# Dealing the stick-breaking turns whole behind the slots of a chunked scan

## The diff under test

After a slot, the number of quarters drawn so far was the rounded-down share of all 528 quarters; now it is four times the rounded-down share of the 132 turns. The first two slots draw none in either. What each quarter does, and all waits, stay as they were.

```diff
@@ program @@
             for n in range(CHUNKS + 1):
                 for _ in lap(n):
                     k += 1
-                    due = max(0, k - SB_START) * quarters // (slots - SB_START)
+                    due = max(0, k - SB_START) * (quarters // 4) // (slots - SB_START) * 4
                     for _ in range(due - given):
                         next(sticks)
                     given = due
```

## The program it belongs to

```python
# group A: generalized delta-rule scan over time
sa = einsum('bhvk,bhk->bhv', S, -kk_t)
S  = S * w_t + sa[..., None] * (kk_t * a_t) + v_t[..., None] * k_t
y  = einsum('bhvk,bhk->bhv', S, r_t)
# group B: stick-breaking attention, strictly causal
z = (q @ k.T) / sqrt(64)
log_beta = log_sigmoid(z)
log_1m = where(mask, log_beta - z, 0)
A = where(mask, exp(log_beta + reverse_cumsum(log_1m) - log_1m), 0)
o = A @ v
# after both
h += rmsnorm(concat(A, B) @ w_out)
h += rmsnorm(relu(rmsnorm(h) @ w_up)**2 @ w_down)
```

## Where the time went without the edit

| what | before |
|---|---|
| median of 3 runs | 1544.0 us (1537.9 to 1544.14) |
| the profiled execution | 1545.22 us, span 1543.5 us |
| TensorE matmuls busy | 1470.6 us (95%) |
| VectorE busy | 1050.4 us (68%) |
| ScalarE busy | 806.7 us (52%) |
| GpSimd busy | 297.9 us (19%) |
| granted TensorE clock, mean | 0.985 of full |

### Its profile

The page is one execution under the profiler, slowest core; times in us unless marked ns, Lnnn a source line. Parts: engine busy times, 40 slices in busy tenths (PEclk is TensorE's granted clock), DMA queues, the critical chain, the costliest instruction groups (busy, mean ns, idle before and its releaser), DMA issues. The chain is left out here.

```text
span 1543.5 us, 36784 instructions
## 1 busy us (share of the span) xinstructions
PE 1470.6 (95%) x15392; PEld 1246.9 (81%) x15392; DVE 1050.4 (68%) x1530; ACT 806.7 (52%) x1396; POOL 297.9 (19%) x307
## 2 busy tenths in 40 slices
PE   6999999995998999999999998999999999999997
PEld 6999999994777777777767876888888888888886
DVE  6244435444878887889767769888888667555466
ACT  6255445353877777778665545333333343433352
POOL 6233425440101011010100001233322033100020
PEclk9999999996999999999999999999999999999999
DMA  4433552637423223321244565777777599775543
GB/s 184 138 125 116 200 214 97 228 113 214 119 54 91 56 51 75 72 51 27 95 97 109 150 232 177 250 255 258 258 259 246 196 335 319 290 249 191 191 164 136
DMA packets 120221, 258.06 MB, mean 167 GB/s; under 512 B 9201, under 2 KB 50289, under 8 KB 119809
## 3 DMA queue, kind: packets, MB, share of 16 engines
q1 hardware_dynamic: 115536, 239.33, 47.9%
q10 hardware_dynamic: 3744, 13.85, 2.3%
q0 software_dynamic: 784, 2.65, 0.7%
HBM read 167.67 MB, written 86.85 MB: 165 GB/s over the span
## 5 line engine op out<-in xcount | busy, mean ns | idle before, releaser
L2422 DVE TENSOR_TENSOR tail_tl<-tail_down_raw,tail_th 128x1024 fp32r<-128x1024 f32 x84 | 108.5, 1334 | 90.6 <-ACT tail_th L2104 90.6
L2104 ACT ACTIVATE tail_th<-tail_down_raw 128x1024 fp32r<-128x1024 f32 x84 | 84.4, 1052 | 130.7 <-PE tail_bank L2711 87.9
L2711 PE MATMUL tail_bank<-tail_th 128*128 128x512 f32 x336 | 131.4, 391 | 2.0 <-DVE tail_tl L2422 2.0
L2711 PE MATMUL tail_bank<-tail_th,tail_tl 128*128 128x512 f32 x336 | 131.5, 391 | 0.0
L2711 PE MATMUL tail_bank<-tail_tl,tail_th 128*128 128x512 f32 x336 | 131.2, 390 | 0.0
L689 PE MATMUL inproj_acc<-xn_xl,inproj_wh 128*128 128x348 f32 (+1 forms) x384 | 123.4, 321 | 0.0
L689 PE MATMUL inproj_acc<-xn_xh,inproj_wl 128*128 128x348 f32 (+1 forms) x384 | 123.2, 321 | 0.0
L689 PE MATMUL inproj_acc<-xn_xh,inproj_wh 128*128 128x348 f32 (+1 forms) x384 | 123.2, 321 | 0.0
L569 DVE TENSOR_TENSOR inproj_wl<-xn_raw,inproj_wh 128x1024 fp32r<-128x1024 f32 x27 | 34.7, 1286 | 94.7 <-ACT inproj_wh L445 94.7
L2641 PE MATMUL tail_bank<-tail_th,tail_ah 128*128 128x512 f32 x240 | 93.7, 390 | 1.6 <-ACT tail_u L2219 0.8
L2641 PE MATMUL tail_bank<-tail_tl,tail_ah 128*128 128x512 f32 x240 | 93.6, 390 | 0.0
(11 more groups left out here) (394 smaller groups left out, 4419.0 us busy)
## 6 DMA issues: line engine op xcount, KB each, us to landing
tail_down_raw<-u_scratch SPq DMA_DIRECT2D x56, 512.0 KB, 3.8
tail_raw<-in_w_up SPq DMA_DIRECT2D x32, 512.0 KB, 7.0
u_scratch<-tail_u_sums SPq DMA_DIRECT2D x16, 1024.0 KB, 5.7
tail_down_raw<-d_scratch SPq DMA_DIRECT2D x32, 512.0 KB, 4.6
xn_raw<-in_w_in SPq DMA_DIRECT2D x27, 512.0 KB, 4.8
p_scratch<-inproj_out ACTq DMA_DIRECT2D x26, 520.0 KB, 2.7
tail_w_quad<-in_w_down SPq DMA_DIRECT2D x12, 1024.0 KB, 9.3
d_scratch<-tail_w_quad SPq DMA_DIRECT2D x12, 1024.0 KB, 9.6
```

The lines of the kernel that those rows point to most:

```text
L2104: act.activation(op_high[b][:, j, :], down_raw[c % len(down_raw)][:, j, :], ACT.Copy).then_inc(down_high, 1)
L2422: dve.tensor_tensor(op_low[b][:, j, :], down_raw[c % len(down_raw)][:, j, :], op_high[b][:, j, :].bitcast(F32), ALU.subtract).then_inc(dow ...
L2711: last = pe.matmul(downs[pass_of(c) % 2][o][:, :], u[:, own_tile], w[:, f * HALF:(f + 1) * HALF], start=(n == 0 and f == 0 and j == 0), st ...
```

## On the chip

Change in run time: +0.52%.

The changed kernel took 1553.16 us (median of 6 runs, 1547.62 to 1555.13), the kernel before 1543.78 us (median of 6, 1537.9 to 1549.38). The ratio is 1.0052, with a 95% interval of 1.0033 to 1.007. Measured once more, beside other runs of the kernel before, it was 1.0060 (1.0045 to 1.0076). So the change makes the kernel slower by 8 to 9 us.

The account below looks back on a forecast made before the run. TensorE was taken to bind the mixing stage most nearly, VectorE close behind. Empty slots add 8 us (9 by VectorE's idle), fuller slots return 1 to 3, leaving about 6: 1550 us, range 1538 to 1562.

Parts of the forecast that it names:

- The likeliest of the three cases: Whole kernel: time within 0.5% of the kernel before, chance 0.40, against 0.22 for faster and 0.38 for slower.
- Ten empty slots at about 1.0 us each, less the 0.16 us of a mean slot: Mixing stage, slots without sticks: TensorE waits for evictions, 10 x (1.0 - 0.16) = 8 us more.
- The pair of evictions 2.09 us apart: Stage's start, VectorE: read as a slot without sticks, with 1.42 us of wait for TensorE; 3.29 us with a wide turn.
- The other sum: Mixing stage, the ten empty slots counted by VectorE's idle time: 10 x (1.42 - 0.5) = 9 us more.
- The tenth empty slot: Mixing stage: one of ten slots carrying no turn, all priced alike at 1.0 - 0.16 us of TensorE's waiting.
- The fuller slots: Mixing stage, 132 slots with a whole turn: the fourth quarter covers the handover better, 1 to 3 us back in all.
- the other side that was named: Constant cut behind each turn's fourth quarter takes 0.1 us of wait from each of 132 slots: 13 us back, 1537 us.

## Looking back

### Why the prediction was right, and where it was not

Forecast were 1550 us with a range of 1538 to 1562, by about 6 us more idle time of TensorE; measured were 1553.2 us, 9.4 us more by the medians. The direction and the range held. The likeliest of the three cases, within 0.5%, was narrowly missed: the ratio was 1.0052, and 1.0060 when measured again. The cause is the one that was forecast, but some of the sizes were off in opposite directions, so that the closeness of the number is in part luck.

**The main cause.** Dealt out whole and rounded down, the 132 turns leave slots of the scan without sticks. In such a slot TensorE finishes its products and has nothing to do until VectorE or ScalarE has evicted them. Behind nine such slots it waited 9.5 us, against 0.9 us at the same places before. With those nine filled by half a turn from their neighbours and nothing else changed, the waits were 2.1 us and the ratio fell from 1.0052 and 1.0060 to 1.0014. With the nine slots held empty in the kernel before, their quarters going to the slot behind each (7 where there were 3 or 4), the waits were 9.9 us and the ratio rose to 1.0078. So the empty slots are shown both ways, as 6 to 7 of the 8 to 9 us.

**Ten empty slots at about 1.0 us each, less the 0.16 us of a mean slot.** As waits this held for nine of them: 9.5 us over nine is 1.06 us each, from nothing to 3.07 us. But the reading behind it was wrong. The pair of evictions 2.09 us apart, at 382.55 and 384.64 us, was taken for a slot without sticks at the stage's start. The scan begins at 361 us, and this is its tenth slot, in which three quarters are drawn; the sticks are only narrow there. In the kernel before:

```profile
382.92 0.49 PE L1500 MATMUL mix_cb<-mix_wn,mix_tri 128*128 128x128 f32 x2
```

The same pair of evictions without any sticks between them stands in the first lap, 1.99 us apart:

```profile
365.19 0.68 DVE L1249 TENSOR_TENSOR mix_krk<-mix_bank,early_masks 128x512 f32<-128x512 f32 x1
367.18 0.45 DVE L1252 COPY_PREDICATED mix_zi<-early_masks,mix_bank 128x256 f32<-128x256 uint32 x1 [1.30 <-PE mix_bank L1371]
```

The two places happen to be much alike, and the 1 us for TensorE was an estimate that neither gives. It came out well as a mean of very unequal waits. How long each is depends on what stands ahead of the eviction in the other engine's queue. The Trainium skill, page "TensorE: Matmul & The Clock Gate", section "Architectural detail: the array is 16× 32×32, not 1× 128×128", says that ScalarE and VectorE take their queue strictly in order; the trace agrees, as the 3.07 us wait stood behind a rounding of 1.04 us that ScalarE had to finish first. Nine more empty slots, with the slot behind each doubly full, added 5 to 7 us.

The other sum, 10 x (1.42 - 0.5) = 9 us from VectorE's idle time, took its 1.42 from the same pair, and no row was given for its 0.5.

**The tenth empty slot was taken for one like the others, 0.84 us.** This term was mis-sized. It is the third slot of the stage, and without it the sticks start a slot later. Put into the kernel before by itself, the late start cost 2.6 us (ratio 1.0017, 1.0005 to 1.003), and 0.0014 was left of the changed kernel's loss when the other nine were filled. Where in the stage it costs them the traces don't show.

**The fuller slots give back 1 to 3 us.** In TensorE's busy time they give back more, and in the kernel's time nothing. Less half of the time at half clock, TensorE was busy an estimated 372.2 to 372.6 us in the stage when the turns were dealt by quarters and 365.9 to 368.4 us when nearly all were whole, 4 to 6 us less. Part of it is seen at the switch from the sticks to the scan: from the start of the last stick product to that of the first scan product it took 0.24 us in the mean in the kernel before and 0.21 us in the changed one, at full clock and without the waits, some 150 to 160 times. But a kernel whose turns are nearly all whole, with the old start and no slot empty, took 1.0003 (0.999 to 1.0017) of the kernel before: 5.5 us less busy, it was 4.0 us more idle. The same run settles the other side that was named, by which the constant cut would take 0.1 us of wait from each slot and 13 us in all: it takes no wait, and no time within 0.17%.

**What was not in the sum at all.** Idle time of TensorE was in places followed by half clock: 0.55 of the full clock in the 3.8 us behind the longest wait. Over the stage the granted clock was 0.50 for 20.5 us in one trace of the changed kernel and for 13.7 us in the other, against 10.2 us before. Half of the difference is the most that this can have cost, 5.1 us in the first and 1.7 us in the second. So it is no small part of the loss in some executions, and it about undid what the fuller slots gave back in the first trace. It doesn't tell the kernels apart: with the nine slots filled the clock was 0.50 for 20.5 us too.

**What stays open.** The waits don't add to a fixed price. The same nine empty slots, with 9.5 to 9.9 us of waits, cost 12 us in the dealing by quarters (where the slot behind is fuller too), 6 to 7 us in the changed kernel (1.0052 and 1.0060 against 1.0014), and about 1.5 us by the medians when the turns are dealt whole but rounded up, so that they start a slot earlier (1.0010, against 1.0003 with the slots filled as well). As idle time of one trace each they cost 8.5 us (32.1 against 23.6), 4.5 us (33.0 against 28.5) and 4.7 us (32.3 against 27.6). So the last two prices are alike in the traces; why the medians aren't was not settled, and the intervals are 0.0024 to 0.0037 wide, so that it can be scatter. Where the 4 to 5 us of idle time arise that whole turns have without empty slots (28.5 and 27.6 against 23.6, with 2.1 and 2.4 us of waits behind the shared slots) was not traced. Nor was it tried why "issue" held TensorE for 2.80 us behind slot 17 in one trace of the changed kernel.

### What to carry to other kernels

When a second stream of work fills the handovers of a first one, what matters is that no handover is left without filling; dealing it out in smaller pieces is worth having where the number of whole pieces is smaller than the number of gaps. Look at the remainder: 132 turns over 142 slots leave ten empty, and in net those ten, not the 132 full ones, set the difference. The price of a bare handover can be read from a place in the old profile where the filling is missing, but make sure on every engine's timeline that it is missing there, look also at what else the other engine's queue holds, and round so that the filling doesn't start late. And compare two traces over the same work: windows that begin at the same microsecond hold different work once one kernel has fallen behind.

### What the runs showed that was not expected

- One slot without filling at the start of a 400 us stage cost 2.6 us (1.0017, 1.0005 to 1.003), though in its trace most of the delay at slot 9 (2.1 us) had gone by slot 20 (0.8 us).
- Dealing whole turns moves 4 to 6 us from TensorE's busy time, and puts about as much into its idle time, so that the busy time by itself says nothing of a gain.
- The bare waits come back nearly to the hundredth in different orders of work: 3.07 us at slot 75 in the changed kernel, in its second trace, with nine more empty slots, and in the kernel before with nine slots held empty; 1.00 us at slot 60 in the first, second and last of these, 0.99 in the third. Rounding up changed them (1.36 us, behind slot 73 now, and 2.30 us).
- TensorE's "issue" time is not so steady: behind slot 17 it was 2.80 us in the changed kernel, 1.06 us in the kernel before, and none before slot 20 in the changed kernel's second trace. Summed from 380 us to the stage's end it was 10.0 us in the changed kernel and 11.2 us before, so it doesn't make the difference between the two.
